# Layer-1 mixer as one block: projection and output products tile by tile between the steps of the matrix memory

## The diff under test

The five stages become one, `mlstm_layer`. PE's work on the projection and the output product is cut into 65 "fillers", each of which ends in one of two PSUM banks: ("x", n) turns half a tile of x, ("p", n) multiplies one tile by one chunk of w_in (chunks of 400 and 448 columns, the gates' columns in the first), ("t", n) turns half a tile of mixed rows, ("o", n) multiplies them by half of w_out. A filler waits until the one two places before has been copied out: by ACT for p, t and half of x, by DVE for o (the copy is the residual addition) and the other half of x. Before the first step PE does all turns of x and tile 0's projection. In step t it places tile t + 1's projection and tile t - 1's output product between the products of the matrix memory, in the order shown. The weights of the projection are loaded by chunk and tile, 35 loads in a ring of two; w_out, gain and shift are loaded behind the chunks of tile 0; the sample states take the ring's place after the last chunk. The gates are now computed tile by tile: ACT does so after the last chunk's copy. The norm of tile t - 1 is spread over step t. The projected rows and the turned mixed rows are kept for two tiles and for one. The prompt state has a zeroed other half for each head, so that its product uses all 128 rows; PSUM banks are moved to free two for the fillers; the states are stored beside later work. In the sample tile the addition to the states is made in three parts. The core of the diff:

```diff
...
+O_CHUNKS = [(2688, 400)] + [(448 * i, 448) for i in range(6)]
+NOC = len(O_CHUNKS)
...
+def odd_fillers():
+
+    items = [("x", 0), ("x", 1)] + [("p", 0)]
+    for c in range(1, NOC):
+        items.append(("p", c))
+        if c < 5:
+            items += [("x", 2 * c), ("x", 2 * c + 1)]
+    for t in range(TILES):
+        if t:
+            items += [("t", 2 * t - 2), ("t", 2 * t - 1)]
+        more = [("p", NOC * (t + 1) + c) for c in range(NOC)] if t + 1 < TILES else []
+        out = [("o", 2 * t - 2), ("o", 2 * t - 1)] if t else []
+        items += more[0:3] + out + more[3:]
+    return items + [("t", 2 * SAMP), ("t", 2 * SAMP + 1), ("o", 2 * SAMP), ("o", 2 * SAMP + 1)]
...
+                def load_w(s):
+                    a, m = O_CHUNKS[s % NOC]
+                    if s >= 2:
+                        sp.wait_ge(fill_mm, FILL_AT["p", s - 2] + 1)
+                    sp.dma_start(w[:, s % 2, :, 0:m], wv[:, :, a:a + m]).then_inc(w_in[s % 2], 16)
+
+                load_w(0)
+                load_w(1)
...
+                for s in range(2, NOC):
+                    load_w(s)
+                sp.dma_start(w_out[:, :, :], A["w_out_o"].rearrange("(k p) n -> p k n", p=P)).then_inc(out_in, 16)
...
+                for s in range(NOC, NOC * TILES):
+                    load_w(s)
+                sp.wait_ge(fill_mm, FILL_AT["p", NOC * TILES - 1] + 1)
+                sp.dma_start(Ss, A["cn_s"]).then_inc(ss_in, 16)
...
+                def fill(what, n):
+                    i = FILL_AT[what, n]
+                    if i >= 2:
+                        pe.wait_ge(fill_kept[FILL_BY[i - 2]], FILL_COUNT[i - 2])
+                    o = fill_bank(i)
...
+                        pe.wait_ge(w_in[n % 2], 16 * (n // 2 + 1))
+                        for k in range(KD):
+                            mm = mmul(o[:, 0:m], xT[:, k, t * P:(t + 1) * P], w[:, n % 2, k, 0:m], start=k == 0, stop=k == KD - 1)
+                    elif what == "t":
+                        pe.wait_ge(mix_ok, n // 2 + 1)
...
+                pe.wait_ge(here, 16 * 5)
+                for key in FILL[0:2 + NOC + 8]:
+                    fill(*key)
+                cumulate(0)
+                for t in range(TILES):
+                    ahead = t + 1 < TILES
+                    if t:
+                        fill("t", 2 * t - 2)
+                        fill("t", 2 * t - 1)
+                    turn_qk(t)
+                    if ahead:
+                        fill("p", NOC * (t + 1))
+                    spread_e(t)
+                    grams(t)
+                    if ahead:
+                        fill("p", NOC * (t + 1) + 1)
+                    last_rows(t)
+                    if ahead:
+                        fill("p", NOC * (t + 1) + 2)
+                    turn_scaled(t)
+                    if t:
+                        fill("o", 2 * t - 2)
+                    turn_weights(t)
+                    if t:
+                        fill("o", 2 * t - 1)
+                    if ahead:
+                        fill("p", NOC * (t + 1) + 3)
+                        numerators(t)
+                        for c in range(4, NOC):
+                            fill("p", NOC * (t + 1) + c)
+                        cumulate(t + 1)
                     else:
...
+                        sample_numerators(t)
+                        sample_states()
+                pe.wait_ge(ss_ok, 1)
+                for key in FILL[-4:]:
+                    fill(*key)
...
+                        norm_root(t - 1)
+                    if ahead:
+                        for c in range(4, NOC):
+                            keep("p", NOC * (t + 1) + c)
+                        gates(t + 1)
+                    if t:
+                        norm_scale(t - 1)
                     act.wait_ge(ms_ok, t + 1)
                     a_(ms[:, 2, :], ms[:, 1, :], ACT.Sqrt).then_inc(root, 1)
...
+                    if t:
+                        residual(t - 1)
...
+                    if one and t:
+                        norm_factors(t - 1)
                     ch(tt(attT[:, :, :], Em[:, :, :], Em[:, :, :], ALU.mult))
                     ch(V.tensor_reduce(ms[:, 0, :], attT[:, :, :], AX, ALU.add))
                     tsc(ms[:, 1, :], ms[:, 0, :], 1.0 / DV, 1e-6, ALU.mult, ALU.add).then_inc(ms_ok, 1)
+                    if ahead:
+                        gates(t + 1)
+                    if t:
+                        norm_end(t - 1)
                     dve.wait_ge(root, t + 1)
...
-        with nc.sbuf_tensor("mix_o", [P, TILES, D], F32) as mix:
-            with consts(nc, "mlstm", A, B) as C, nc.sbuf_tensor("proj_o", [P, TILES, INO], F32) as proj:
-                with nc.sbuf_tensor("xT_o", [P, KD, TILES * P], F32) as xT:
-                    turn(nc, "turn_o", C, x, xT)
-                    project(nc, "in_o", A["w_in_o"], INO, xT, proj)
-                mlstm(nc, C, A, proj, mix, O)
-            out_project(nc, "out_o", B, lambda t, k: mix[:, t, k * P:(k + 1) * P], A["w_out_o"], A["ln1_g1"], A["ln1_b1"], x)
+        mlstm_layer(nc, B, A, x, O)
...
```

More of the change, by code:

```diff
@@ L174, in last @@
     return ap.unsqueeze(2).to_broadcast([ap.shape[0], ap.shape[1], n])
[L177 to L222, removed]
 IN_CHUNKS = [(0, 512), (512, 512), (1024, 512), (1536, 256), (RW, 512), (RW + 512, INE - RW - 512)]
@@ L1615 @@
 ROWS = [P] * SAMP + [NB * NS]
[L1618 to L1637, removed]
-                    for i in range(2):
-                        n = 2 * t + i
-                        dve.wait_ge(turned, n + 1)
-                        src = bank[:, n % 4, :].rearrange("p (k x) -> p k x", k=4)
-                        nc.vector.tensor_copy(xT[:, 4 * i:4 * i + 4, t * P:(t + 1) * P], src).then_inc(kept, 1)
 def layer_norm_vector(nc, dve, ch, x, t, sem_sum, sem_root, sem_norm, stats, mv, gain, shift):
@@ new lines, in sample_states @@
+                def sample_states():
+                    pe.wait_ge(dsel_ok, 1)
+                    mmul(bank[:, 0, 64:64 + NB * H], C["ones"], dsel[:, :, :].rearrange("p a b -> p (a b)"), start=True, stop=True).then_inc(dcol, 1)
+                    for p in range(PAIRS):
+                        pe.wait_ge(spread, PAIRS + p + 1)
+                        for g in range(2):
+                            for b in range(NB):
+                                mm = mmul(bank[g * 64:(g + 1) * 64, SST[b // 2], b % 2 * VA:(b % 2 + 1) * VA], big[:, b, g * 64:(g + 1) * 64], va[:, 2 * p + g, :],
+                                          start=True, stop=True)
+                        mm.then_inc(stp, 1)
@@ new lines, in begin, with residual @@
+                    V.tensor_copy(va[:, :, 0:DV], h3(row(t)[:, 2 * AW:2 * AW + H * DV]))
+                def residual(t):
+                    for i in range(2):
+                        f = FILL_AT["o", 2 * t + i]
+                        dve.wait_ge(fill_mm, f + 1)
+                        part = x[:, t, i * 512:(i + 1) * 512]
+                        stt(out=part, in0=part, scalar=ALPHA, in1=fill_bank(f), op0=ALU.mult, op1=ALU.add).then_inc(fill_kept["v"], 1)
+                    dve.wait_ge(fill_kept["v"], FILL_COUNT[FILL_AT["o", 2 * t + 1]])
+                    V.bn_stats(stats[:, 0, :], x[:, t, 0:512])
+                    ch(V.bn_stats(stats[:, 1, :], x[:, t, 512:D]))
+                    ch(V.bn_aggr(mv[:, 0:2], stats[:, :, :]))
+                    tsc(mv[:, 2:3], mv[:, 1:2], 1e-5, None, ALU.add).then_inc(s_sum, 1)
@@ new lines, in norm_factors, with norm_end @@
+                def norm_factors(t):
+                    dve.wait_ge(s_root, t + 1)
+                    ch(V.reciprocal(mv[:, 4:5], mv[:, 3:4]))
+                    stt(out=mv[:, 5:6], in0=mv[:, 0:1], scalar=-1.0, in1=mv[:, 4:5], op0=ALU.mult, op1=ALU.mult).then_inc(s_sum, 1)
+                def norm_end(t):
+                    dve.wait_ge(out_in, 48)
+                    dve.wait_ge(s_norm, t + 1)
+                    ch(tt(x[:, t, :], x[:, t, :], gain[:, :], ALU.mult))
+                    tt(x[:, t, :], x[:, t, :], shift[:, :], ALU.add).then_inc(x_ok, 1)
@@ L2592, in _ @@
+                for n in (1, 3, 5, 7, 9):
+                    keep_x(n)
+                    if n == 1:
+                        gates(0)
                 begin(0)
                 for t in range(TILES):
-                    one = t < SAMP
-                    q, k = proj[:, t, 0:AW], proj[:, t, AW:2 * AW]
-                    if not one:
-                        dve.wait_ge(here, 80)
+                    one, ahead = t < SAMP, t + 1 < TILES
+                    m = m_p if one else m_s
+                    q, k = row(t)[:, 0:AW], row(t)[:, AW:2 * AW]
```

329 lines of the change are left out of this document (219 added, 110 removed).

## What the kernel has to compute

```python
q, k, v, o, i_pre, f_pre = split_last(x @ w_in, MLSTM_SIZES)        # 1024 -> 3088 columns
ig = soft_cap(i_pre + b_i); lf = log_sigmoid(soft_cap(f_pre + b_f))
# over chunks of rows, with state c (values x keys), n, m:
b = cumsum(lf); d = where(causal, b_t - b_j + ig_j, -inf); g = b + m
mt = maximum(g, d.max(-1)); w_inter = exp(g - mt)
att = exp(d - mt) * (q @ k.T)
h = (w_inter * (c @ q) + att @ v) / maximum(abs(w_inter * (n @ q) + att.sum(-1)), exp(-mt))
c = dec * c + sum_j w_state_j * v_j k_j ;  n = dec * n + sum_j w_state_j * k_j ;  m = mt[-1]
out = (rms_norm(h) * sigmoid(o)) @ w_out                               # 1024 -> 1024
x = layer_norm(ALPHA * x + out)
```

## The kernel as it stood

| | us |
|---|---|
| median of 3 runs | 4738.75 |
| lowest, highest | 4730.71, 4748.27 |
| the profiled execution | 4733.34 |
| its span, first to last instruction | 4731.7 |
| busy in the span: PE, DVE, POOL, ACT | 3910.0, 2875.1, 1554.9, 923.5 |
| mean granted clock of TensorE | 0.889 |

### One profiled run, no edit

The page is one execution under the profiler, slowest core; times in us unless marked ns, Lnnn a source line. Parts: engine busy times, 40 slices in busy tenths (PEclk is TensorE's granted clock), DMA queues, the critical chain, the costliest instruction groups (busy, mean ns, idle before and its releaser), DMA issues. The chain is left out here.

```text
span 4731.7 us, 50105 instructions
## 1 busy us (share of the span) xinstructions
PE 3910.0 (83%) x17006; PEld 2870.4 (61%) x17006; DVE 2875.1 (61%) x6217; ACT 923.5 (20%) x2495; POOL 1554.9 (33%) x1334
## 2 busy tenths in 40 slices
PE   9798858767988799798897696568889799889885
PEld 4577833434866677676675344355667677667664
DVE  0255522312898988677777202524998987677776
ACT  0133111111221344310111001201222344201111
POOL 0012024310053455455553000000162555455552
PEclk9888868888999899899998896569999899999997
DMA  3000157653487899999997110012597999999995
GB/s 128 31 19 17 38 147 210 180 184 117 166 310 287 310 418 417 374 374 397 399 398 279 64 52 23 3 63 108 186 335 268 346 417 417 354 393 401 400 401 200
DMA packets 339452, 1139.27 MB, mean 241 GB/s; under 512 B 34548, under 2 KB 116597, under 8 KB 311229
## 3 DMA queue, kind: packets, MB, share of 16 engines
q0 software_dynamic: 159840, 570.77, 31.9%
q1 hardware_dynamic: 164654, 487.75, 28.2%
q10 hardware_dynamic: 14704, 77.55, 4.0%
HBM read 1043.70 MB, written 87.73 MB: 239 GB/s over the span
## 5 line engine op out<-in xcount | busy, mean ns | idle before, releaser
L1953 POOL DMA_INDIRECT peer_ru<-in_u_rows,peer_expert x512 | 790.6, 1544 | 1200.4 <-DVE peer_dot L2228 904.2
L2068 PE MATMUL peer_bank<-region,peer_v 128*128 128x288 f32 x4096 | 1029.9, 416 | 150.4 <-DMA peer_v<-in_v 115.2
L2021 PE MATMUL peer_bank<-peer_xT,peer_u 128*128 128x288 f32 x4096 | 1037.2, 410 | 43.2 <-ACT peer_hidden L2134 43.2
L2068 PEld LDWEIGHTS peer_bank<-region,peer_v 128*128 128x128 f32 x4096 | 797.7, 195 | 382.6 <-DMA peer_v<-in_v 121.6
L2021 PEld LDWEIGHTS peer_bank<-peer_xT,peer_u 128*128 128x128 f32 x4096 | 777.1, 193 | 251.3 <-issue 46.5
L2218 DVE SCALAR_TENSOR_TENSOR y<-peer_rv,peer_weight,y 128x1024 f32<-128x1024 f32 x512 | 655.4, 1280 | 131.1 <-ACT peer_weight L2084 97.3
L2228 DVE CUSTOM_DVE_ANT_0 peer_ru<-peer_ru,x 128x1024 f32<-128x1024 f32 x512 | 622.6, 1216 | 29.2 <-DMA peer_ru<-in_u_rows,peer_expert 28.8
L1961 POOL DMA_INDIRECT peer_rv<-in_v_rows,peer_expert x512 | 551.1, 1076 | 263.5 <-issue 136.9
L2082 ACT ACTIVATE peer_act_g<-peer_dot 128x1 f32<-128x1 f32 x512 | 103.5, 202 | 1221.2 <-DVE peer_dot L2228 1210.8
L2348 DVE TENSOR_TENSOR region<-region,peer_bank 128x288 f32<-128x288 f32 x496 | 219.7, 450 | 163.3 <-PE peer_bank L2068 161.3
L1943 POOL MEMSET y<- 128x1024 f32 x4 | 3.7, 952 | 830.1 <-POOLq L143 830.1
(11 more groups left out here) (482 smaller groups left out, 4608.8 us busy)
## 6 DMA issues: line engine op xcount, KB each, us to landing
peer_u<-in_uT SPq DMA_DIRECT2D x128, 1024.0 KB, 8.7
peer_v<-in_v SPq DMA_DIRECT2D x64, 2048.0 KB, 13.5
mla_keys<-in_keysT SPq DMA_DIRECT2D x256, 144.0 KB, 4.0
scratch_early<-peer_hidden ACTq DMA_DIRECT2D x64, 576.0 KB, 9.1
scratch_grids<-region ACTq DMA_DIRECT2D x24, 1536.0 KB, 10.5
region<-scratch_grids SPq DMA_DIRECT2D x32, 1152.0 KB, 27.7
region<-scratch_early SPq DMA_DIRECT2D x64, 576.0 KB, 7.5
mla_vals<-in_cache_ckv POOLq DMA_DIRECT2D x256, 128.0 KB, 4.3
```

The source lines that it names most:

```text
L1953: pool.indirect_dma_start(ru[:, n % U_ROWS, :], None, u_rows, bass.IndirectOffsetOnAxis(ap=expert[:, T, k:k + 1], axis=0)).then_inc(ru_in[ ...
L2021: mm = mmul(bank[:, 4 + i % 2, 0:TD], u[:, h % URING, i % 2, k, :], xT[:, k, :], start=k == 0, stop=k == KD - 1)
L2068: mm = mmul(bank[:, SUM_BANKS[m % 6], 0:TD], v[:, g % 2, j, c * P:(c + 1) * P], w[:, g % 2, j, :], start=j == 0, stop=j == GI - 1)
```

## Timing with the edit

Change in run time: -2.3%.

The changed kernel takes 4630.19 us (median of 4 runs, 4626.45 to 4636.29) against 4742.71 for the kernel before beside it (4 runs, 4730.71 to 4748.27): ratio 0.977, 95% interval 0.974 to 0.979. The forecast was 4655, range 4610 to 4710. Its profiled execution took 4627.48 us, 105.9 less than the one of before. The stretch from the end of the first channel mixer's norm to the second one's first product is 534.30 us instead of 636.43, so 102.1 of the 105.9 are the change's. The rest is code that nobody changed: what comes ahead of the stretch ended 10.1 us earlier, and what comes behind it, from the second channel mixer's first product on, took 6.3 longer. Experiments are therefore compared by this stretch.

What follows compares the result with a forecast made beforehand. Two stages bound by TensorE at 2.4 GHz, the long one between by a PE, ACT and DVE chain at a low clock. PE's work plus waits summed to 558.1 us against 636.4: 78 less, 4655 us, range 4610 to 4710.

Steps and rivals of the forecast that it cites:

- sample tile: Last tile, from the last projection filler's end through the sample products to the norm's end and adds: 129.8 us.
- Boundary without a norm: First boundary between steps: PE idles through gates, root's table load and mix, 9.9 us; with a norm 12.2.
- Wait on the output weights: Tile 0: 5.24 MB of output weights queue ahead of tile 1's first chunk, so PE stands 9.5 us.
- p6: Last projection filler of a tile: its chunk load starts late, so PE waits 7.5 - 6.1 = 1.4 us.
- PE's own work in a step: PE's matrix-memory products in one step at the upper clock: 13.0 us; with fillers, turns and hand-overs, 71 per inner tile.
- Numerators: Numerator products in a step: 32 records at 0.157 us each at the upper clock, 5.0 us.
- Hand-overs: Within an inner tile: some 18 hand-overs cost PE 1.2 us.
- Cold start: Behind each boundary's idle PE is cold: 16 transposes lose 1.9 us, first filler up to 2.0; 3.5 taken.
- A: Slower rival: the clock stays low between fillers of tiles 0 to 3, which cost twice: 4850 us; chance 0.07.
- B: Near-no-change rival: two chunk loads in flight share the rate, 4.3 us more each, 50 in all: 4705; chance 0.08.
- C: Rival at the boundaries: every table load holds ACT twice its row, 15.4 us: 4670; chance 0.05.
- D: Faster rival: clock holds over boundary idle and sample products, boundary 3 us shorter; 39 less, 4616; chance 0.08.

Runs made afterwards that it cites:

- e3: Changed kernel with the 5.24 MB output-weights load (with the norm's two rows) issued behind tile 2's second chunk instead of ahead of tile 1's first: 4631.2 us, stretch 520.89.
- e4: Changed kernel with two chunk loads in place of 35, all projection products using these two, so results are not the reference's: 4607.6 us, stretch 517.68.
- e2: Changed kernel with the next tile's gates and the norm's root and scaling moved ahead of the last fillers' copies, cumulating behind the numerators: 4589.81 us, stretch 486.65.
- e6: Changed kernel with the edits of e2 and e3 together: 4588.28 us, ratio 0.970, stretch 486.48.
- e5: Kernel before the change, plus seven unread 512-column products in each matrix-memory step to keep PE busy: 4712.57 us, stretch 607.88.
- e9: Changed kernel with the four even heads' numerators on 64 rows of the state, the odd ones on 128: 4654.49 us, stretch 544.89.
- e1: Changed kernel with each step's fillers in one lump behind the numerators instead of between the step's products: 4676.86 us, stretch 577.58.

## Looking back

### Why the prediction was right

Direction and mechanism were right, and the median lay 25 us under the forecast. The profiled execution (4627.48) lay 27.5 under it: 24 of them in the stretch (534.3 against 558.1), 4 in code that nobody changed. The stretch shrank by 102 us where 78 were forecast. Apart from the start and the end, every row below lay over what was measured, so errors that cancel had little part in the result. Term by term, predicted and measured:

| term | predicted | measured |
|---|---|---|
| start | 15.9 | 17.3 |
| before the first step | 55 | 54.0 |
| tile 0 | 70 | 67.2 |
| tile 1 | 85.4 | 80.2 |
| tiles 2 and 3 | 87.7 each | 82.3, 82.0 |
| sample tile | 129.8 | 124.7 |
| end and barrier | 26.6 | 26.6 |

**Waits: right.** Boundary without a norm 9.9 against 9.5 (idle of 3.98 and 4.82 with the cumulating product between); with a norm 12.2 against 11.9. Wait on the output weights 9.5 against 10.34. p6 1.4 against 1.5. Taken away, they gave back about that: e3 13.4 us where 12.5 were priced, e4 about 20 up to the sample tile, where about 21 were. In e2 the idle time at the boundaries was priced right (46.5 us, 45.0 seen), but 14 us for products at the lower level behind it too high: 60.5 in all, where 47.7 came back. Mending e2's and e3's waits together (e6) showed what the forecast didn't say: the terms are separate only while each leaves the other's cover alone.

**PE's own work in a step: too dear.** This is the step that failed in size. Without the boundary an inner tile was to take 75.5 us and took 70.4. Numerators 5.0 against 3.6 (16 distances of 0.223): the record's price, 0.157, came from a channel mixer row of six. That row holds two shapes, four records of 128 columns, 0.111 us apart, and two of 32 columns, 0.21 and 0.13 apart, and its 0.94 us end with the whole 0.27 of the last one. A record of 128 columns thus cost 0.111 there, as the numerators' records do now. And the zero half of the state, which the forecast didn't price, takes 3.1 us from the 6.7 that the clock alone gives (16 x 0.42, e5); e9 shows half of that by itself. The old 11.6 thus fell by 4.9 through the clock and 3.1 through the shape, taken in this order; with the shape first (16 x 0.43 = 6.9 at the lower level, e1) it is 4.7 through the shape and 3.3 through the clock. Hand-overs 1.2 against nothing seen. Cold start 3.5 against 1.7: only the transposes lose, the first filler is at the upper level again in tiles 2 and 3. State products 1.5 against 1.0, the small ones 0.7 against 0.5.

**Sample tile.** From p6 to the first spread 47.0 against 43.6; from there to the mix's end 82.8 against 81.0. Most of the first difference stands ahead of DVE's first add (19.6 predicted, 17.0 measured), where transposes and e products were less cold than taken (e products 1.8 us, at the upper level); the output fillers behind it gave 0.5 (16.3 against 15.8). The sample products stayed at the lower level, as taken; half of the state products ran at the upper one (3.35 us for 32, the others 4.74).

**Rivals.** A (clock) did not come: the fillers stand 6.11 us apart. B (loads share the rate) did not: 1.5 us per tile at p6, no wait at p2. C did not: the second table load ends at 2835.01 and the logarithm starts at 2835.02, so a load costs its row and no more. The Trainium skill, page "ScalarE: Activation LUTs", section "What ACT_TABLE_LOAD costs", adds a drain to each switch of set; this trace has none in that 0.01 us, nor in the 0.02 us between the end of the exp ahead (2833.71) and the load. D had one of its parts, the warm first filler, and the total came nearer to it (4616) than the cause does: the boundary was not shorter, and the sample products not faster.

### What to carry to other kernels

Work placed between the steps of a chain pays for PE twice, as cover and by the clock, but each in-order engine that serves both has to be ordered by who waits: here the next step's gates and the norm's steps behind the fillers' last copies cost 48 us, nearly half as much as the whole change gained. A one-time load in a queue of just-in-time loads costs what sticks out of the spare time of the load behind it; compute that spare time for each place, and split the load over several. And price a product by a row of its own shape, and look first whether the row holds that shape alone.

### What was not expected of the hardware

Products that alternate between 128 and 64 rows stand 0.42 us apart at the upper clock and 0.73 at the lower one, pairs of 128 rows each 0.22 at the upper one and 0.43 at the lower one (e1): here the half filled with zeros is cheaper than the half left out.

The sample products start at the upper level in the kernel after (0.46 us for the first pair, where the lower level has 0.80) and are at the lower one within the next 16 records (3.64, then 3.81 per 16), at a granted clock of 0.51 from 3040 to 3080 with PE busy 35.50 of 40.00 us. In e2, e4 and e9 the first pair already takes 0.77. Why the clock falls there stays open; nothing was run on it.
